# Sums of squares for nine RMS norms: ones as the stationary operand instead of the squares

## The diff under test

Before, each tile of squares is the stationary operand and one column of ones the moving one: two matmuls for the two halves of the tokens leave the sums as two columns of bank 7, with tokens on partitions. VectorE then scales and adds the epsilon, ScalarE takes the root, VectorE the reciprocal (all on 128x2), two matmuls with the identity spread the columns over all partitions, and ScalarE copies the bank to RST. After, the 128x128 matrix of ones is the stationary operand and the squares are the moving one: one matmul with 256 columns leaves the sums in all partitions. ScalarE takes the root from the bank straight to RST, with the scale and the epsilon in the same instruction, and VectorE takes the reciprocal of RST in place. The waits for RST move with it.

```diff
 def stat(stage, j, n):                       # TensorE
     if j == 0:
         take7()
     pe.wait_ge(s_sq, sq_at[stage] + j + 1)
-    i = (xx_at[stage] + j) % 3
-    for t in range(2):
-        mm = pe.matmul(banks[7][:, t:t + 1], XX[:, i, t * P:(t + 1) * P], ones[:, 0:1],
-                       start=(j == 0 and t == 0), stop=(j == n - 1), skip_group_check=True)
-    mm.then_inc(s_sqmm, 1)
-
-def over_rows(stage):
-    pe.wait_ge(s_rc, rms_no[stage] + 1)
-    for t in range(2):
-        mm = pe.matmul(banks[7][:, t * P:(t + 1) * P], NV[:, t:t + 1].to_broadcast([P, P]), ident,
-                       start=True, stop=True)
-    mm.then_inc(s_bc, 1)
-    last7[0] = (s_rst, rms_no[stage] + 1)
+    pe.matmul(banks[7][:, 0:T], ones, XX[:, (xx_at[stage] + j) % 3, :], start=(j == 0),
+              stop=(j == n - 1), skip_group_check=True).then_inc(s_sqmm, 1)
+    if j == n - 1:
+        last7[0] = (s_rt, rms_no[stage] + 1)
...
-def root_only(stage):                        # ScalarE
-    act.wait_ge(s_ms, rms_no[stage] + 1)
-    act.activation(NV[:, :], NV[:, :], ACT.Sqrt).then_inc(s_rt, 1)
-
-def root_rows(stage):
-    act.wait_ge(s_bc, rms_no[stage] + 1)
-    act.activation(RST[:, :], banks[7][:, 0:T], ACT.Copy).then_inc(s_rst, 1)
-
 def root(stage):
-    root_only(stage)
-    root_rows(stage)
+    act.wait_ge(s_sqmm, sq_at[stage] + n_sq[stage])
+    act.activation(RST[:, :], banks[7][:, 0:T], ACT.Sqrt, scale=1.0 / (P * n_sq[stage]),
+                   bias=cst("eps")).then_inc(s_rt, 1)
...
-def root_mean(stage, n):                     # VectorE
-    ada_finish()
-    dve.wait_ge(s_sqmm, sq_at[stage] + n_sq[stage])
-    dve.tensor_scalar(NV[:, :], banks[7][:, 0:2], 1.0 / n, 1e-6, ALU.mult, ALU.add).then_inc(s_ms, 1)
-
-def root_inverse(stage):
+def root(stage):
     dve.wait_ge(s_rt, rms_no[stage] + 1)
-    dve.reciprocal(NV[:, :], NV[:, :]).then_inc(s_rc, 1)
+    dve.reciprocal(RST[:, :], RST[:, :]).then_inc(s_rst, 1)
...
-root_only("at")                              # ScalarE, in hgrn()
+act.wait_ge(s_ps, NP_)
+root("at")
 copies(1)
...
 copies(2)
-root_rows("at")
 copies(3)
```

More of the change, by code:

```diff
@@ L38 @@
 CST_FIELDS = [("ident", 128), ("ones", 128), ("blk", 128), ("gmask", 128), ("lmask", 384), ("istack", 64),
-              ("slopes", 16)]
+              ("slopes", 16), ("eps", 1)]
 def offsets(fields):
@@ L212, in two_blocks @@
         s_sc, s_bt, s_ga, s_gb = sem("sc"), sem("bt"), sem("ga"), sem("gb")
-        s_sq, s_sqmm, s_ms, s_rt, s_rc, s_bc, s_rst = (
-            sem("sq"), sem("sqmm"), sem("ms"), sem("rt"), sem("rc"), sem("bc"), sem("rst"))
+        s_sq, s_sqmm, s_rt, s_rst = sem("sq"), sem("sqmm"), sem("rt"), sem("rst")
         s_nm, s_h, s_pad, s_sh, s_mix, s_lora, s_lo = (
@@ L275, in two_blocks @@
         STA = sb(ctx, "STA", [P, P])
-        NV = sb(ctx, "NV", [P, 2])
         RST = sb(ctx, "RST", [P, T])
@@ L472, in two_blocks @@
         rms_no = {"x": 0, "o": 1, "f": 2, "f2": 3, "p": 4, "at": 5, "o2": 6, "m": 7, "m2": 8}
+        n_sq = {"x": 16, "o": 16, "f": 16, "f2": 16, "p": 16, "at": 8, "o2": 16, "m": 16, "m2": 16}
         split_at = {"r": 0, "k": 16, "v": 32, "o": 48, "f": 64, "p": 80, "o2": 96, "m": 112}
@@ L671, in rms @@
                     stat(stage, j, n)
-                over_rows(stage)
             def stat_behind(stage):
@@ L677, in hook @@
                         stat(stage, 4 * g - 4 + ci, ND)
[L678 to L683, removed]
                 return hook
@@ L941, in hook @@
                 def hook(g, ci, half):
-                    if g == 1 and ci == 0 and half:
-                        over_rows("p")
                     if g == 1 and ci == 3 and half:
@@ L1007, in hgrn @@
                     mm.then_inc(gP.sem, 1)
-                over_rows("at")
                 for n in range(1, 8):
@@ L1094, in tensor_program @@
                 first, final = f1 is g_m[0][0], f2 is g_m[-1][1]
-                gemm(f1, xd, lambda k: (s_xl, split_at["m"] + k + 1), lim, stage="m" if first else None,
-                     hook=rows_in_second("m") if first else None)
+                gemm(f1, xd, lambda k: (s_xl, split_at["m"] + k + 1), lim, stage="m" if first else None)
                 gemm(f2, fb, lambda k, done=done: (s_fl, done + k + 1), lim,
@@ L1620, in walk, with rms @@
                 walk_to(place[number] + 1)
-            def root_mean(stage, n):
-                ada_finish()
-                dve.wait_ge(s_sqmm, sq_at[stage] + n_sq[stage])
-                dve.tensor_scalar(NV[:, :], banks[7][:, 0:2], 1.0 / n, 1e-6, ALU.mult, ALU.add).then_inc(s_ms, 1)
-            def root_inverse(stage):
-                dve.wait_ge(s_rt, rms_no[stage] + 1)
-                dve.reciprocal(NV[:, :], NV[:, :]).then_inc(s_rc, 1)
[L1631 to L1636, removed]
+            def root(stage):
+                dve.wait_ge(s_rt, rms_no[stage] + 1)
+                dve.reciprocal(RST[:, :], RST[:, :]).then_inc(s_rst, 1)
+            def rms(stage):
+                root(stage)
                 dve.wait_ge(s_rst, rms_no[stage] + 1)
@@ L1699, in residual @@
             def residual(stage, lo=None, first=None):
-                rms(stage, D)
+                rms(stage)
                 for jj in range(8 + (2 if lo else 1)):
@@ L1987, in hook @@
                     if g == 10 and ci == 2:
-                        root_mean("at", 1024)
                         diagonal(0)
@@ L2054, in hgrn @@
                 update(1)
-                root_inverse("at")
+                root("at")
                 dve.wait_ge(s_mk, 16)
@@ L2091, in normed @@
                 dve.tensor_tensor(MX[:, u % 4, :], PJ[:, j, :], RST[:, :], ALU.mult).then_inc(s_nm, 1)
-            n_sq = {"x": 16, "o": 16, "f": 16, "f2": 16, "p": 16, "at": 8, "o2": 16, "m": 16, "m2": 16}
             dve.wait_ge(s_first, 32)
@@ L2098, in vector_program @@
             dve.wait_ge(s_sc, 1)
-            rms("x", D)
+            rms("x")
             walk_to(32)
@@ L2191, in evac_p @@
                 if g == 0:
-                    root("p", D)
+                    root("p")
                 else:
@@ L2211, in vector_program @@
                     if n_um == 0:
-                        rms("m", D)
+                        rms("m")
                     for t in range(4):
@@ L2328, in constants @@
     put("ones", 1.0)
+    put("eps", 1e-6)
     put("blk", head[:, None] == head[None, :])
```

## What the kernel has to compute

```python
def rmsnorm(x, gain):
    xf = x.astype(jnp.float32)
    y = xf * lax.rsqrt(jnp.mean(xf * xf, axis=-1, keepdims=True) + EPS)
    return (y * gain.astype(jnp.float32)).astype(x.dtype)
```

## Where the time went without the edit

| | |
|---|---|
| median of 3 runs | 3066.24 us (3058.11 to 3073.37) |
| the profiled execution | 3069.58 us, span 3067.8 us |
| TensorE matmul busy | 2782.6 us, 91% |
| VectorE busy | 1902.7 us, 62% |
| ScalarE busy | 1272.5 us, 41% |
| L707 matmul, 256 columns (XB, WLb), mean | 283 ns |
| L705 weight load (XB, WHb), mean | 191 ns |
| sums of squares (L657), TensorE busy | 86.3 us in 544 records |
| granted TensorE clock, 1059 to 1073 us (norm f) | 0.50 |

### Its profile

The page is one execution under the profiler, slowest core; times in us unless marked ns, Lnnn a source line. Parts: engine busy times, 40 slices in busy tenths (PEclk is TensorE's granted clock), DMA queues, the critical chain, the costliest instruction groups (busy, mean ns, idle before and its releaser), DMA issues.

```text
span 3067.8 us, 46214 instructions
## 1 busy us (share of the span) xinstructions
PE 2782.6 (91%) x19782; PEld 2423.5 (79%) x19782; DVE 1902.7 (62%) x2499; ACT 1272.5 (41%) x1732; POOL 110.1 (4%) x143
## 2 busy tenths in 40 slices
PE   2379996889897999999999999999999999999998
PEld 2268885777776878888888888888888888888887
DVE  4877672766764477657756756555746556565664
ACT  1134343322313465445535545554555444343443
POOL 0021001111100000000000000000000000000000
PEclk9989997989888889999999999998999999999999
DMA  8746661323224446667665554442353555555552
GB/s 321 260 147 213 225 240 41 117 76 101 83 77 168 137 155 216 209 202 227 212 225 173 172 175 130 161 165 69 124 179 122 194 179 192 187 176 199 179 192 83
DMA packets 289213, 514.14 MB, mean 168 GB/s; under 512 B 10096, under 2 KB 122736, under 8 KB 288880
## 3 DMA queue, kind: packets, MB, share of 16 engines
q1 hardware_dynamic: 286016, 500.21, 48.8%
q0 software_dynamic: 2560, 7.90, 0.8%
q10 hardware_dynamic: 432, 3.07, 0.3%
HBM read 508.91 MB, written 2.10 MB: 167 GB/s over the span
## 4 chain that ended last, share of the span: by engine, by line
PE 83%; DVE 8%; ACT 5%; issue 3%; DMA 1%; DVEq 0%; POOL 0%; ACTq 0%
PE ps L705 44%; PE ps L707 22%; DVE ACCa L1593 3%; PE ps L657 2%; PE ps L844 1%; PE ps L839 1%; PE ps L829 1%; PE ps L1063 1%; PE ps L732 1%; DVE WLb L1610 1%; ACT WHb L1117 1%; PE ps L643 1%; ACT WHa L1117 1%; PE ps L796 1%; PE ps L726 1%
## 5 line engine op out<-in xcount | busy, mean ns | idle before, releaser
L705 PE MATMUL ps<-XB,WHb 128*128 128x512 f32 x2304 | 838.7, 407 | 22.7 <-DVE WLb L1610 18.8
L707 PE MATMUL ps<-XB,WLb 128*128 128x256 f32 x2304 | 651.7, 283 | 0.0
L1610 DVE TENSOR_TENSOR WLb<-RAWb,WHb 128x2048 fp32r<-128x2048 f32 (+1 forms) x196 | 426.2, 2192 | 313.0 <-ACT WHb L1117 312.7
L705 PEld LDWEIGHTS ps<-XB,WHb 128*128 128x128 f32 x2304 | 441.1, 191 | 131.7 <-issue 16.2
L1610 DVE TENSOR_TENSOR WLd<-RAWd,WHd 128x2048 fp32r<-128x2048 f32 x144 | 328.2, 2290 | 317.2 <-ACT WHd L1117 317.2
L1117 ACT ACTIVATE WHb<-RAWb 128x2048 fp32r<-128x2048 f32 (+1 forms) x196 | 356.6, 1832 | 327.3 <-PE ps L707 325.5
L705 PE MATMUL ps<-XD,WHd 128*128 128x512 f32 x1280 | 459.7, 402 | 2.2 <-DVE WLd L1610 2.2
L707 PEld LDWEIGHTS ps<-XB,WLb 128*128 128x128 f32 x2304 | 443.0, 192 | 0.4
L1117 ACT ACTIVATE WHd<-RAWd 128x2048 fp32r<-128x2048 f32 x144 | 274.4, 1915 | 355.4 <-PE ps L707 355.4
L705 PE MATMUL ps<-FB,WHd 128*128 128x512 f32 x1024 | 363.3, 398 | 0.0
L707 PE MATMUL ps<-XD,WLd 128*128 128x256 f32 x1280 | 361.4, 282 | 0.0
(11 more groups left out here) (324 smaller groups left out, 3542.5 us busy)
## 6 DMA issues: line engine op xcount, KB each, us to landing
RAWb<-in_ffn_w_in SPq DMA_DIRECT2D x168, 512.0 KB, 5.1
RAWd<-in_w_up SPq DMA_DIRECT2D x64, 1024.0 KB, 5.4
RAWd<-in_w_down SPq DMA_DIRECT2D x64, 1024.0 KB, 5.1
RAWa<-in_ada_w SPq DMA_DIRECT2D x48, 1024.0 KB, 5.7
RAWa<-in_rwkv_w_rkv SPq DMA_DIRECT2D x48, 1024.0 KB, 6.0
RAWb<-in_ffn_w_out SPq DMA_DIRECT2D x36, 1024.0 KB, 5.1
RAWs<-in_ada_w SPq DMA_DIRECT2D x32, 1024.0 KB, 5.0
RAWb<-in_w_in SPq DMA_DIRECT2D x44, 512.0 KB, 4.8
```

The source lines that it names most:

```text
L705: pe.matmul(bank[:, :], WH[tag][:, w, o:o + P], acts(k), start=(k == 0), stop=False)
L707: mm = pe.matmul(bank[:, 0:T], WL[tag][:, w, o:o + P], acts(k)[:, 0:T], start=False, stop=last)
L1610: dve.tensor_tensor(WL[tag][:, n % WN, 0:size], RAW[tag][:, slot, 0:size], WH[tag][:, n % WN, 0:size].bitcast(F32), ALU.subtract).then_inc ...
```

## Expected

The prediction took TensorE to bound the kernel, with 83% of the chain of waits. Its terms, +7 - 1 - 1 + 1.5 - 3.5 = +3 us, gave 3069 us, between 3056 and 3084, with no change at 0.80.

## Measured

New time over old: 0.9959, so close to no change.

The changed kernel takes 3055.61 us (median of 20 runs, 3044.73 to 3063.06), the kernel before 3067.48 us in the same 20 rounds (3056.66 to 3076.46). The ratio is 0.9959, with a 95% interval of 0.9947 to 0.9972: about 12 us, or 0.4%, faster. The profiled execution has a span of 3054.4 us against 3067.8 us.

A forecast was written before the change was run, and what follows sets the result against it.

The forecast's parts named there:

- Sums inside the stream: 88 of the 136 sums, inside the matmul stream: 0.43 us each instead of 0.34, entered as 7 us more.
- The clock in x and f: Norms x and f, 16 sums alone each: full clock would give 3 + 6 us back, taken at 40%, 3.5 us.
- The matmuls over the rows in m: Two matmul pairs over the rows leave the matmul stream, a gain of some 1 us.
- The tail from the last sum to the first use of the scale tile: Chain from last sum to RST: 2.2 us instead of 2.35; the six exposed norms win under 1 us.
- The reciprocal of the attention norm: Attention norm, reciprocal over 256 columns on VectorE's chain: a loss of about 1.5 us.

## Review

### Why the prediction was wrong

The prediction was 3069 us, no change, between 3056 and 3084. The kernel took 3055.61 us, 12 us faster than before, just below the range; the interval of the ratio, 0.9947 to 0.9972, leaves no room for no change.

The main cause of the outcome is the clock granted to TensorE while the 16 sums of norms x and f run. With one moving column a matmul, the series took 13.8 us each, and the clock stood at 0.50 through norm f although TensorE was busy for 11.84 of 12 us. With 256 moving columns they take 9.83 and 9.88 us, the clock coming back to 1.00 on the way (0.72 over the 12 us of norm f). With x and f alone changed, the kernel took 3057.74 us against 3064.55 us (0.9981, 0.9963 to 0.9999). Neither the swap of the operands nor the shorter tail is needed for it: a kernel that keeps the squares stationary and the old tail, and only streams 128 columns of ones a matmul instead of 1, took 9.95 us for the sums of f at a clock of 0.74, and 3047.94 us in all against 3064.55 us (0.9933, 0.9906 to 0.9959). The second cause is a wait that the change took out of norm m, 4.4 us by the traces: before, ScalarE stood 4.79 us there for two small matmuls that TensorE had further back in its program.

Point by point:

- **Sums inside the stream: +7 us forecast, nothing measured. This step was wrong.** The forecast had each of the 88 sums that lie between weight matmuls cost more than before, 0.43 us instead of 0.34 (rounded so, 8 us rather than 7). The 0.34 us came from one piece of the chain of waits; but such a piece is cut where the next matmul's record starts, and is not what the sum adds. That is read from the pitch, the time from one sum's start to the next, less the weight matmuls between them. In the first group of norm m the sums follow each other in the kernel before (timeline) as

```profile
2330.75 0.50 PE L657 MATMUL ps<-C,XX 128*128 128x1 f32 x4
...
2332.60 0.50 PE L657 MATMUL ps<-C,XX 128*128 128x1 f32 x4
...
2334.45 0.50 PE L657 MATMUL ps<-C,XX 128*128 128x1 f32 x4
```

  and in the kernel after as

```profile
2321.80 0.60 PE L654 MATMUL ps<-XX,C 128*128 128x256 f32 x2
...
2323.65 0.60 PE L654 MATMUL ps<-XX,C 128*128 128x256 f32 x2
...
2325.49 0.60 PE L654 MATMUL ps<-XX,C 128*128 128x256 f32 x2
```

  Both come every 1.85 us. Four pairs of weight matmuls at 0.35 us are 1.41 us of it, so either sum adds 0.44 us: the new sum's price was right and the old one's was 0.1 us too low, 88 times. The 692 us behind norm m, which hold the sums of m2, 12 of them in the stream, also take as long in both kernels (691.7 and 691.6 us).

- **The clock in x and f: 9 us forecast if it comes back, taken at 40%. The mechanism was right, but the sum held too little of it.** The two series became 7.9 us shorter, where the forecast had entered 3.5 us; this alone puts the sum off by 4.4 us. The 9 us were 3 in f and 6 in x (16 tiles at the 0.42 us that it named for x would have made it 7); measured were 3.9 us in each, as the first part of either series still ran at half clock. The Trainium skill, TensorE: Matmul & The Clock Gate, section "What's actually happening", says that the slow clock is the default and that activity releases it. The trace agrees for the wide sums (0.72 in the stretch of f) and shows that being busy with weight loads beside one-column matmuls did not release it here (0.50).

- **The matmuls over the rows in m: 1 us forecast for the two pairs of them that leave the stream. This step was wrong, as it priced their time and not their place.** In m ScalarE waited 4.79 us for them and VectorE 5.01 us, TensorE later stood 2.23 us for a weight chunk that was split late, and then ran at half speed for a while (0.72 over 6 us). With m alone changed the kernel took 3060.59 us against 3065.39 us (0.9989, 0.9977 to 1.0002), and TensorE's gap is gone: between the same two weight matmuls norm m takes 39.3 us instead of 43.8.

- **The tail from the last sum to the first use of the scale tile: 2.2 us forecast instead of 2.35, 2.33 measured at the last norm. Nearly right, and worth nothing.** The reciprocal over 256 columns, estimated at 1.75 us from those over 2 and 16 columns, takes 1.75 us. Changing the six norms other than x, f and m gave 1.0008 (0.9994 to 1.0022).

- **The reciprocal of the attention norm: +1.5 us forecast, 3.0 us measured. The wait was right, what followed it was left out.** At the same point of the recurrence TensorE waited 0.75 us for VectorE before (timeline of the kernel before)

```profile
2160.01 1.09 PE L1005 MATMUL ps<-C,PJ 128*128 128x128 f32 x8 [0.75 <-DVE AM L2039]
```

  and waits 2.28 us after (timeline of the kernel after):

```profile
2147.57 1.75 DVE L1596 RECIPROCAL RST<-RST 128x256 f32<-128x256 f32 x1
...
2150.52 1.10 PE L986 MATMUL ps<-C,PJ 128*128 128x128 f32 x8 [2.28 <-DVE AM L2001]
```

  That is the forecast 1.5 us. Behind the longer wait the granted clock falls; it is 0.72 over 6 us (windows of the kernel after), where it was 1.00 before:

```profile
2150.00:2156.00 6.00, 5.33 (x32) 5.12 (x33) 5.09 (x6) 3.11 (x3) 0.00 (x0) 0.72 0.91 333
```

  Between the same two weight matmuls the recurrence takes 52.2 us instead of 49.2. It takes 52.2 us too with the six norms other than x, f and m changed, and 49.2 to 49.3 us in the kernels with x and f alone changed, with m alone changed and with the wide ones, all of which keep the short reciprocal there.

The traces of the two kernels agree with this account. These are the times between the same two of the large, split weight matmuls (for x, from the start of the span to the first one):

| stretch | before, us | after, us |
|---|---|---|
| up to the first of the split weight matmuls, with norm x | 178.7 | 175.3 |
| around norm f | 44.0 | 40.6 |
| around norm p | 63.8 | 62.1 |
| attention recurrence | 49.2 | 52.2 |
| around norm m | 43.8 | 39.4 |

The differences are -6.8 us for x and f, -4.4 us for m, and +1.3 us for p and the attention norm, -9.9 us in all. Two other stretches differ as much, and nearly cancel: +5.4 us in the first block's recurrence (423 to 954 us), where no norm lies, and -5.2 us around the attention norm's sums (14.8 and 9.5 us), which two other kernels with the old sums pass in 9.8 us. Neither is put down to the change.

By the medians of the kernels with only a part changed they are -6.8 us (x and f), -4.8 us (m) and +1.2 us (the other six), -10.4 us in all against -11.9 us for the whole change. The intervals of these parts are some 8 to 11 us wide, so that the medians alone would close the account only roughly.

What stays open is whether the old arrangement with wide ones is faster than the changed kernel. Each against the kernel before beside it, it won 16.6 us (4 runs) and the change 11.9 us, with intervals that overlap (0.9906 to 0.9959 and 0.9947 to 0.9972). Part of a lead is seen: it has no 1.75 us reciprocal in the recurrence, which is worth the 3.0 us above, while its norm m, with the gap, takes 42.1 us against 39.4. Another part of the difference between the two traces does not come from the norms: a stretch without any norm, from 1567 to 1771 us, takes 204.3 us before, 204.0 us after and 199.4 us with the wide ones.

### What to carry to other kernels

A row of one-column matmuls can keep TensorE busy by the profile (11.84 of 12 us here) and still at half clock (0.50): look at the granted clock of the stretch before cutting work. Here more columns for the moving operand, which is more work, brought the clock back. Price an instruction in a stream by the pitch of the stream with and without it, never by one piece of a chain. When a small instruction stands in another engine's queue between two steps, ask where in that queue it stands and who is held meanwhile; its own duration says little (0.60 us here, against waits of 4.79 and 5.01 us). Compare two traces between the same two instructions around a change, as the stretches in which nothing changed can differ by several us too.

### What the runs showed of the hardware that was not expected

Doing more made the kernel faster: the same 64 loads and matmul records of norm f with 128 moving columns instead of 1 took 9.95 us instead of 13.79. At full clock, in the stream, the narrow and the wide sum cost the same 0.44 us. VectorE's reciprocal has a long time per column: 165 ns for 2 columns, 253 ns for 16, 1751 ns for 256, some 6.25 ns a column, where a multiplication of two 128x256 tiles took 0.42 us. The granted clock in the profile can mislead in the first stretch: it gives 1.00 for the sums of x in both kernels, while their pace before (13.78 us for 64 records, as in f at 0.50) is that of half clock. A longer wait cost twice its length: 1.5 us more of waiting in the attention recurrence came with a clock of 0.72 over the 6 us around and behind it, and the stretch grew by 3.0 us.
